# A hybrid pool/retention/MoE step on one core: the first tile of the output projection is turned inside the last head, the vector and tensor engines are reordered behind it, the last expert's waits are filled with idle products, and the first loads are reordered

## The chip, the cores and the metric

The kernel runs on one core of a Trainium2 chip. The metric is the device time in microseconds (us) of that core. The engines are TensorE (PE in the rows, its weight loads PEld), VectorE (DVE), ScalarE (ACT), GpSimd (POOL) and SyncE (SP), which here only issues transfers. L12 means line 12 of the kernel.

## What is computed

1032 tokens (1024 of one prompt, 8 samples of one token each) pass through one layer with D = 1024, all in float32:

```python
h = rmsnorm(x, g_mix)
u, q, k, v, ga, gb = split(h @ w_in)          # 512, 512, 512, 1024, 1024, 1024 columns
pool_out = pool_mixer(u, ...)                 # windowed means, then a product with w_pool
ret_out  = head_group_norm(retention(q, k, v, state))   # 4 heads, chunks of 128 tokens
mixed = sigmoid(ga) * pool_out + sigmoid(gb) * ret_out
x = x + mixed @ w_out
h2 = rmsnorm(x, g_ffn)
x = x + hier_moe(h2, ...)                     # 32 experts of width 256, 2 per token
y = rmsnorm(x, g_final)
```

The pool history and retention state of the prompt and of the 8 samples are outputs too.

## The kernel before

Every float32 product is split: an operand is rounded by ACT to a "high" tile (fp32r), DVE forms the remainder, the "low" tile, and PE makes three products, high by high, high by low, low by high (`three`, lines 844 to 846). So PE follows an ACT pass and a DVE pass over each operand.

**Front.** SP issues the loads by a list written out by hand: nine row tiles of x (`xall`), the pieces of the first head's weights (`raw`, three buffers, 256 KB a piece), and then the tables `cs` (rotation), `misc` (masks) and `hc` (head constants). Piece q waits until DVE has finished low piece q-3. The nine row tiles are normalised and turned by PE in three groups (`h_over`, L1731, six banks); the last two columns k of a group need a bank that DVE frees with the group's own first low parts. `low_group(g, ks)` (L1946) makes the low parts of group g; `normalise` (L163 to L167, L1939) scales three row tiles. DVE waits once for all three tables (`const_in[1]`, 48) before it copies the head constants (L2046) and rotates q and k (L2061 to L2064). The first nine products of head 0 are ordered by `FIRST`: (u, q, k) of the first third of the tokens, with `h_over(1)` ahead of the third product and `h_over(2)` ahead of the fifth.

**Heads.** For each head nine products of u, q, k, then nine chunks c. PE: `before(c)`, `project(c)` (gates and v), `attend(c-1)` (L1877 to L1889). DVE: scores, state update (L2114), and `finish` with `finish_rest`, the group norm of one chunk (L1997 to L2018). POOL adds and stores the result as `mixed_d` in HBM. Chunk 8 holds the samples: their states are loaded in four pairs through two buffers (`load_states`, SP), grown by PE (L1741, `grow`) and DVE (L2023, `update`), stored, and read by PE (L1749, `read`); this part, `attend_samples`, is laid between the first products of the next head. After head 3 there is no next head, and it stands in stage C.

**Stage C.** Tile t of `mixed` is loaded back (`mixed_in`), turned by PE (`mixed_over`, L857, into banks 0 and 1), split by ACT (L697) and DVE (`low_mixed`, L1057), and multiplied with w_out, eight row blocks k (`out_product`, L871), for nine tiles. The w_out blocks 0 to 2 are split during head 3, blocks 3 to 7 are loaded whole (`wo_raw`) and split after it by ACT (L486) and DVE (`low_wout_rest`, L492). From t = 1 on, the router runs between the products; its weights and two copies of g_ffn are loaded by SP after the last chunk's sum of POOL (`sum_done`), and PE's L943 waits for them. Each engine takes its list in order; nothing is scheduled at run time.

**Experts.** 32 experts, each: up products (24), a transpose (`a_over`, L1002), down products (12). The last expert has no successor to lay over its waits. `idle_products` is the name that the change gives to products whose result nobody reads; six of these already stand between stage C and the experts (L965).

## Time and profile before

| | us |
|---|---|
| median of 3 runs | 1060.94 (1058.55 to 1061.08) |
| the profiled execution's own time | 1059.97 |
| its span in the trace | 1058.2 |
| PE busy | 982.4 (93% of the span) |
| DVE busy | 739.5 (70%) |
| ACT busy | 443.4 (42%) |
| POOL busy | 217.7 (21%) |
| DMA moved | 190.24 MB |
| share of PE in the chain that ended last | 83% (DVE 8%, DMA 4%) |

Busy shares are means over stages with different limits, so they say only that PE is nearly always at work; where it isn't, and for whom it waits, stands in the waits and in the timeline of one stretch. The mean granted TensorE clock is 0.972 of full speed (full is 2.4 GHz, half is 1.2 GHz).

### The profile page before, as it was taken

The page shows a single profiled execution, that of the slowest core. Times are in us where ns is not written, and L with a number is a line of the kernel's source. Part 1 is how long each engine was busy: PE and PEld are TensorE (multiplying, and loading weights), DVE is VectorE, ACT ScalarE, POOL GpSimd, SP SyncE. Part 2 cuts the span into 40 slices and gives each one's busy share as a digit, 9 for nine tenths or more (in the row PEclk, how much of TensorE's full clock was granted, in tenths as well). Part 3 has the DMA queues.
Part 4 walks back from the last instruction along what each step waited for, and adds up shares of the span by engine and source line. Part 5 has one row for each costly group of instructions (what it writes and reads, how often), then busy time and mean ns, then how long its engine had stood idle before and what let it go on. Part 6 is the DMA issues. An engine that isn't in the chain of part 4 may idle for free.

```text
span 1058.2 us, 16461 instructions
## 1 busy us (share of the span) xinstructions
PE 982.4 (93%) x5342; PEld 845.9 (80%) x5343; DVE 739.5 (70%) x1616; ACT 443.4 (42%) x738; POOL 217.7 (21%) x223
## 2 busy tenths in 40 slices
PE   5799999999989999999997999978999999999970
PEld 4798888988879888898875888857888888888850
DVE  5584457855568555684556555669999999999955
ACT  6422113011130111301112221136899888898854
POOL 0001221012200122011220000012444443454310
PEclk9899999999999999999998999989999999999995
DMA  7610205111051110501016443269999999999828
GB/s 251 227 30 26 65 21 168 41 39 52 26 162 41 34 57 26 172 31 60 11 64 220 165 160 119 103 242 386 388 391 401 393 393 390 393 395 388 299 35 324
DMA packets 74727, 190.24 MB, mean 180 GB/s; under 512 B 12503, under 2 KB 47555, under 8 KB 62227
## 3 DMA queue, kind: packets, MB, share of 16 engines
q1 hardware_dynamic: 61403, 159.66, 39.9%
q0 software_dynamic: 13248, 29.62, 9.6%
q8 instruction: 41, 0.67, 0.3%
q14 instruction: 35, 0.29, 0.1%
HBM read 167.43 MB, written 38.68 MB: 195 GB/s over the span
## 4 chain that ended last, share of the span: by engine, by line
PE 83%; DVE 8%; DMA 4%; issue 2%; ACT 1%; SPq 1%; DVEq 0%; POOLq 0%; ACTq 0%
PE bank L1866 17%; PE bank L844 11%; PE bank L846 11%; PE bank L845 11%; PE bank L871 10%; PE bank L1867 9%; PE bank L982 3%; PE bank L901 1%; PE bank L1749 1%; PE bank L1889 1%; DMA raw<-in_w_in_dram 1%; PE bank L1881 1%; PE bank L1877 1%; DMA hc<-const_head_tables_dram 1%; DVE x L1355 1%
## 5 line engine op out<-in xcount | busy, mean ns | idle before, releaser
L1233 DVE TENSOR_TENSOR w_lo<-w,w_hi 128x1024 fp32r<-128x1024 f32 x128 | 150.3, 1215 | 0.2 <-DVE vec L1195 0.2
L733 ACT ACTIVATE w_hi<-w 128x1024 fp32r<-128x1024 f32 x128 | 129.7, 1068 | 2.9 <-PE bank L846 2.9
L1866 PE MATMUL bank<-wvg_hi,hT_hi 128*128 128x512 f32 x256 | 104.3, 407 | 0.0
L844 PE MATMUL bank<-w_hi,xT_hi 128*128 128x512 f32 x256 | 102.9, 402 | 1.3 <-issue 1.3
L1866 PE MATMUL bank<-wvg_lo,hT_hi 128*128 128x512 f32 x256 | 101.0, 395 | 0.0
L1866 PE MATMUL bank<-wvg_hi,hT_lo 128*128 128x512 f32 x256 | 100.7, 393 | 0.0
L846 PE MATMUL bank<-w_hi,xT_lo 128*128 128x512 f32 x256 | 100.3, 392 | 0.0
L845 PE MATMUL bank<-w_lo,xT_hi 128*128 128x512 f32 x256 | 99.7, 390 | 0.0
L844 PE MATMUL bank<-hT_hi,wuqk_hi 128*128 128x344 f32 x288 | 95.4, 331 | 4.4 <-ACT line L1656 4.1
L1697 ACT ACTIVATE v<-bank 128x256 f32<-128x256 f32 x32 | 12.3, 383 | 201.2 <-PE bank L1867 201.2
L2193 POOL TENSOR_TENSOR mixed<-onorm,pgate 128x256 f32<-128x256 f32 x36 | 37.8, 1050 | 278.6 <-DVE onorm L2018 278.6
L845 PE MATMUL bank<-hT_lo,wuqk_hi 128*128 128x344 f32 x288 | 92.9, 323 | 0.0
L846 PE MATMUL bank<-hT_hi,wuqk_lo 128*128 128x344 f32 x288 | 92.7, 322 | 0.0
L2114 DVE SCALAR_TENSOR_TENSOR state<-state,small,bank 128x256 f32<-128x256 f32 x28 | 13.5, 480 | 109.2 <-PE bank L1889 109.0
L1238 DVE TENSOR_TENSOR w_lo<-w,w_hi 128x1024 fp32r<-128x1024 f32 x64 | 75.6, 1222 | 20.0 <-ACT w_hi L740 20.0
L1415 POOL DMA_INDIRECT sum_d<-y,icol x28 | 45.5, 1624 | 138.1 <-ACT y L770 125.3
L1867 PE MATMUL bank<-wvg_hi,hT_hi 128*128 128x256 f32 x256 | 71.8, 281 | 0.0
L1867 PE MATMUL bank<-wvg_hi,hT_lo 128*128 128x256 f32 x256 | 71.8, 280 | 0.0
L1867 PE MATMUL bank<-wvg_lo,hT_hi 128*128 128x256 f32 x256 | 71.8, 280 | 0.0
L2182 POOL TENSOR_TENSOR sg<-sg,gn_b 128x256 f32<-128x256 f32 x36 | 26.7, 741 | 191.5 <-ACT sg L1699 184.7
L740 ACT ACTIVATE w_hi<-w 128x1024 fp32r<-128x1024 f32 x64 | 64.6, 1066 | 0.0
L844 PEld LDWEIGHTS bank<-hT_hi,wuqk_hi 128*128 128x128 f32 x288 | 55.0, 191 | 8.0 <-ACT line L1656 4.7
(256 smaller groups left out, 2397.6 us busy)
## 6 DMA issues: line engine op xcount, KB each, us to landing
w<-in_w_dram SPq DMA_DIRECT2D x96, 1024.0 KB
raw<-in_w_in_dram SPq DMA_DIRECT2D x60, 256.0 KB, 3.2
xall<-in_x_prompt_dram SPq DMA_DIRECT2D x8, 512.0 KB, 7.0
mixed_d<-mixed POOLq DMA_DIRECT2D x32, 128.0 KB, 3.2
sample_state<-in_state_ret_dram SPq DMA_DIRECT2D x16, 256.0 KB, 3.6
out_dram<-sample_state SPq DMA_DIRECT2D x16, 256.0 KB, 4.4
mixed_in<-mixed_d SPq DMA_DIRECT2D x8, 512.0 KB, 4.3
x_again<-in_x_prompt_dram SPq DMA_DIRECT2D x8, 512.0 KB, 3.5
```

Source lines behind the costliest of these rows:

```text
L733: act.activation(hi, whole_w, ACT.Copy).then_inc(S["up_hi"], 1)
L740: act.activation(hi, whole_w, ACT.Copy).then_inc(S["down_hi"], 1)
L844: pe.matmul(out, lhs[0], rhs[0], start=first, stop=False)
L845: pe.matmul(out, lhs[0], rhs[1], start=False, stop=False)
L846: return pe.matmul(out, lhs[1], rhs[0], start=False, stop=last)
L871: mm = pe.matmul(banks[4 - 2 * s + n][:, :], mT[s][xi][:, k, :], wo[k][wi][:, n * 512:(n + 1) * 512], start=(k == 0 and xi + wi == 0), sto ...
L1233: dve.tensor_tensor(lo, whole_w, hi, ALU.subtract).then_inc(S["up_lo"], 1)
L1238: dve.tensor_tensor(lo, whole_w, hi, ALU.subtract).then_inc(S["down_lo"], 1)
L1415: pool.indirect_dma_start(out=sum_d, out_offset=bass.IndirectOffsetOnAxis(ap=index, axis=0), in_=yb[s2][:, :], in_offset=None, bounds_chec ...
L1866: g = pe.matmul(gates, x[xi], wvg[wi][:, 1:3, k, :], start=first, stop=last)
L1867: m = pe.matmul(v[:, 0:DV], x[xi], wvg[wi][:, 0, k, :], start=first, stop=last)
L2193: pool.tensor_tensor(mixed[s][:, :], onorm[:, :], pgate[:, :], ALU.add).then_inc(S["sum_done"], 1)
```

## The change

Front: SP issues the last three row tiles ahead of weight pieces 3 to 5, and `hc` ahead of `misc`. DVE makes the first two low parts of group 1 before it waits for the tables.

Last head and stage C: tile 0 of `mixed` is loaded during head 3 (into the space of `raw`), turned right after the last `project` into banks 0 and 5, split by ACT before the samples' sigmoid and by DVE before `finish` of chunk 7. The samples' read of head 3 goes to bank 7, so that it no longer waits for chunk 7's norm. The w_out blocks 3 and 4 are loaded earlier, to other places. DVE's updates and w_out remainders, and PE's `last_samples`, `mixed_over(1)` and pieces of `out_product(0)`, are interleaved anew. In heads 0 to 2 the masked queries `qm` are made behind `finish` of chunk 7.

Last expert: four idle products ahead of its transpose and two behind it.

```diff
         rw = Region(nc, at_W, 2 * 3 * KT * (P + DV) * 4)
         wo = [[rw.place(f"wo_{n}{k}", [P, D], F32R) for n in ("hi", "lo")] for k in range(KT)]
-        wo_raw = [nc.alloc_sbuf_tensor_at(f"wo_raw{k}", [P, D], F32, offset=rw.where[f"wo_lo{k}"])
...
+        wo_raw = [nc.alloc_sbuf_tensor_at(f"wo_raw{k}", [P, D], F32, offset=at) for k, at in zip(range(3, KT), [
...
         h2T = [rc.place(f"h2T{i}", [P, KT, P], F32) for i in range(2)]
...
@@ -612,11 +616,14 @@

         def first_loads_c(sp, i):
             if i == 0:
+                sp.wait_ge(S["qk_ev"], after(6 * H))
+                sp.wait_ge(S["pool_ready"], after(H))
+                load_wout_rest(sp, range(3, 5))
+                sp.wait_ge(S["w_lo"], after(WOUT0 + 6))
+                load_mixed(sp, 0)
                 sp.wait_ge(S["v_mm"], after(9 * H))
-                load_mixed(sp, 0)
-                load_wout_rest(sp)
+                load_wout_rest(sp, range(5, KT))
             elif i == 1:
-                sp.wait_ge(S["qk_ev"], after(6 * H))
                 load_x(sp, 0)
                 load_mixed(sp, 1)
             elif i == 3:
...
+            s = t % 2
+            for b in range(2):
+                act.wait_ge(S["ct_mm"], after(2 * t + b + 1))
+                act.wait_ge(S["w_mm"], after(t - 1))
+                act.activation(mT[s][0][:, 4 * b:4 * b + 4, :].rearrange("p k n -> p (k n)"), turned_mixed(t, b),
+                               ACT.Copy).then_inc(S["m_hi"], 1)
+
...
-            high(0)
-            round_wout_rest(act, range(4, KT))
+            round_wout_rest(act, range(3, KT))
             for t in range(NT):
                 if t > 0:
...
+        def mixed_over(pe, t):
+            s = t % 2
+            for b in range(2):
+                if b == 0:
+                    pe.wait_ge(mi_in[s], 16 * (t // 2 + 1))
+                if t == 0:
+                    pe.wait_ge(S["sig_done"], after(9 * H - 1))
+                    pe.wait_ge(S["scm_done"], after(8 * H))
+                else:
+                    pe.wait_ge(S["m_lo"], after(2 * (t - 1) + b + 1))
+                for j in range(4):
+                    mm = pe.transpose(turned_mixed(t, b)[:, j * P:(j + 1) * P],
+                                      mi[s][:, (4 * b + j) * P:(4 * b + j + 1) * P], ident)
+                mm.then_inc(S["ct_mm"], 1)
+
...
             last_samples(1)
-            mixed_over(0)
+            pe.wait_ge(S["kz_ev"], after(9 * H))
+            out_product(0, range(0, 3))
             last_samples(3)
-            pe.wait_ge(S["kz_ev"], after(9 * H))
-            pe.wait_ge(S["scm_done"], after(8 * H))
-            out_product(0, range(3))
-            for n in range(4, 7):
-                last_samples(n)
-            mixed_over(1)
-            out_product(0, range(3, KT))
+            last_samples(4)
+            out_product(0, range(3, 5))
+            pe.wait_ge(S["sig_done"], after(9 * H))
+            mixed_over(pe, 1)
+            out_product(0, range(5, 7))
+            last_samples(5)
+            last_samples(6)
+            out_product(0, range(7, KT))
             for t in range(1, NT):
                 if t < CH:
-                    mixed_over(t + 1)
...
@@ -961,8 +974,12 @@
             pe.matmul(banks[7][:, TOTAL:TOTAL + NE], count_b[:, 1, :], before_b[:, NT, :], start=True, stop=True)\
                 .then_inc(S["count_mm"], 1)

-            for i in range(6):
-                pe.matmul(banks[3][:, 0:2 * P], ident, misc[:, 0:2 * P], start=True, stop=True)
+            def idle_products(n, bank):
+
+                for i in range(n):
+                    pe.matmul(bank[:, 0:2 * P], ident, misc[:, 0:2 * P], start=True, stop=True)
+
...
@@ -1026,7 +1043,9 @@
                     up(b, s % SLOTS, s % 2, range(5))
                     down(b - 1, (s - 1) % SLOTS, (s - 1) % 2)
                     up(b, s % SLOTS, s % 2, range(5, KT))
+                    idle_products(4, banks[0])
                     a_over(b, s % 2)
+                    idle_products(2, banks[0])
                     return
                 up(b, s % SLOTS, s % 2)
...
@@ -1462,15 +1481,15 @@
             load_piece(sp, 2, 0, 2)
             load_tile(4)
             load_tile(5)
-            for q in range(3, 6):
-                load_piece(sp, q, 0, q)
             load_tile(6)
             load_tile(7)
             sp.dma_start(xall[0:P - NB, CH, :], x_p[LAST:SEQ, :]).then_inc(rows_in[CH], 16)
             sp.dma_start(xall[P - NB:P, CH, :], x_s).then_inc(rows_in[CH], 16)
+            for q in range(3, 6):
+                load_piece(sp, q, 0, q)
             sp.dma_start(cs[:, :, :], c_cs).then_inc(const_in[1], 16)
+            sp.dma_start(hc[:, :, :], c_hc).then_inc(const_in[1], 16)
             sp.dma_start(misc[:, P:MISC], c_misc[:, P:MISC]).then_inc(const_in[1], 16)
-            sp.dma_start(hc[:, :, :], c_hc).then_inc(const_in[1], 16)
             sp.wait_ge(S["xt_mm"], after(2 * KT))
             for j in range(3):
                 col = (1536, 2560, 3584)[j]
...
+                            high_mixed(act, 0)
                         act.wait_ge(S["gates_sum"], after(h + 1))
...
+
+        def sample_bank(h):
+
...
-                        pe.wait_ge(S["o_used"], after(9 * h + 8))
-                        pe.matmul(banks[6][Q3:P, DV:2 * DV], ps32[:, :], wp[:, :], start=True, stop=True)
+                        if h == H - 1:
+                            pe.wait_ge(S["state_new"], after(8 * H))
+                        else:
+                            pe.wait_ge(S["o_used"], after(9 * h + 8))
+                        pe.matmul(sample_bank(h)[Q3:P, DV:2 * DV], ps32[:, :], wp[:, :], start=True, stop=True)
                     read(n - 3)
                     if n <= 4:
...
+                        if c == CH and h == H - 1:
+                            mixed_over(pe, 0)
...
             normalise(3, 6, 3)
+            low_group(1, range(0, 2))
             dve.wait_ge(const_in[1], 48)
             before_heads = steps.n

             def between_qk(n):

                 if n == 1:
-                    low_group(1, range(KT))
+                    low_group(1, range(2, KT))
                     normalise(6, 9, 4)
                 elif n == 2:
...
-                        dve.tensor_tensor(qm[:, :, :], qT[:, SEQ:NTOK].unsqueeze(2).to_broadcast([P, NB, 32]),
-                                          misc[:, QMASK:QMASK + NB * 32].rearrange("p (b j) -> p b j", b=NB), ALU.mult)
-                        dve.wait_ge(S["g_mm"], after(9 * h + 9))
-                        steps.do(dve.tensor_copy(sg[0][Q3:P, :], banks[1][64:Q3, :]))
                         dve.wait_ge(S["v_ev"], after(9 * h + 9))
                         dve.tensor_tensor(vs[0:32, :], banks[2][64:Q3, 0:DV], vs[64:Q3, :], ALU.subtract)\
                             .then_inc(S["kblk_done"], 1)
+                        dve.wait_ge(S["g_mm"], after(9 * h + 9))
+                        steps.do(dve.tensor_copy(sg[0][Q3:P, :], banks[1][64:Q3, :]))
                         dve.tensor_tensor(sg[0][Q3:P, :], sg[0][Q3:P, :], banks[1][Q3:P, :], ALU.add)\
                             .then_inc(S["gates_sum"], 1)
                     if c > 0:
                         grow_state(c - 1)
+                        if c == CH and last:
+                            low_mixed(dve, 0)
+                            sample_queries()
+                            update(h, 0)
+                            update(h, 1)
+                            low_wout_rest(dve, 0)
+                            low_wout_rest(dve, 1)
                         finish(h, c - 1)
                         finish_rest(h, c - 1)
+                        if c == CH and not last:
+                            sample_queries()
                 assert steps.n == per_head, steps.n

...
-            def lows(g):
-                low_wout_rest(dve, g)
-                if g == 0:
-                    low_mixed(dve, 0)
-            for g in range(4):
-                update(H - 1, g)
-                lows(g)
+            low_wout_rest(dve, 2)
+            update(H - 1, 2)
+            update(H - 1, 3)
+            low_wout_rest(dve, 3)
             finish(H - 1, CH)
             finish_rest(H - 1, CH)
             stage_c_dve(dve)

```

DVE at the joint of head 3 and stage C. Before, from the end of chunk 7's norm (L2014, L2018); L2023 is `update`, L492 a w_out remainder, L1057 `low_mixed(0)`:

```order
L2014 TENSOR_SCALAR onorm<-bank,small 128x256
L2018 TENSOR_TENSOR onorm<-onorm,sg_85 128x256
L2023 SCALAR_TENSOR_TENSOR sample_state_76<-sample_state_76,small,bank 128x512
L492 TENSOR_TENSOR wo_lo_117<-wo_raw_126,wo_hi_116 128x1024
L1057 TENSOR_TENSOR mT_lo_105<-bank,mT_hi_104 128x512 x2
L2023 SCALAR_TENSOR_TENSOR sample_state_77<-sample_state_77,small,bank 128x512
L492 TENSOR_TENSOR wo_lo_119<-wo_raw_127,wo_hi_118 128x1024
L2023 SCALAR_TENSOR_TENSOR sample_state_76<-sample_state_76,small,bank 128x512
L492 TENSOR_TENSOR wo_lo_121<-wo_raw_128,wo_hi_120 128x1024
L2023 SCALAR_TENSOR_TENSOR sample_state_77<-sample_state_77,small,bank 128x512
L492 TENSOR_TENSOR wo_lo_123<-wo_raw_129,wo_hi_122 128x1024
L492 TENSOR_TENSOR wo_lo_125<-wo_raw_130,wo_hi_124 128x1024
```

The changed kernel at the same joint, on DVE, from the samples' keys on; L1076 is `low_mixed(0)` now, L2055 `update`, L494 a w_out remainder, and L2029 the first instruction of chunk 7's norm:

```order
L2172 TENSOR_TENSOR kblk<-ks,misc 128x1024
L2175 TENSOR_TENSOR vs<-bank,vs 32x256
L2178 COPY sg_84<-bank 32x512
L2179 TENSOR_TENSOR sg_84<-sg_84,bank 32x512
L2150 SCALAR_TENSOR_TENSOR state<-state,small,bank 128x256
L1076 TENSOR_TENSOR mT_lo_105<-bank,mT_hi_104 128x512 x2
L2140 TENSOR_TENSOR qm<-qT,misc 128x256
L2055 SCALAR_TENSOR_TENSOR sample_state_76<-sample_state_76,small,bank 128x512
L2055 SCALAR_TENSOR_TENSOR sample_state_77<-sample_state_77,small,bank 128x512
L494 TENSOR_TENSOR wo_lo_117<-wo_raw_128,wo_hi_116 128x1024
L494 TENSOR_TENSOR wo_lo_119<-wo_raw_129,wo_hi_118 128x1024
L2029 TENSOR_TENSOR pgate<-bank,sg_85 128x256
```

Chunk 7's norm now stands behind two updates, two remainders and `low_mixed(0)`; behind it come remainder 5, the other two updates, remainders 6 and 7, and then the samples' norm as before.

PE at the same joint, before: `attend(7)`, the samples' `grow` (L1741), tile 0 turned (L857), the samples' pool product and first read (L1761, L1749), then `out_product(0)` (L871):

```order
L1877 MATMUL bank<-wp,line_69 128x256
L1881 MATMUL bank<-v_83,scm_89 128x256
L1885 MATMUL bank<-state,qx_74 128x256
L1889 MATMUL bank<-v_83,kz_87 128x256
L1741 MATMUL bank<-vs,kblk 128x256 x4
L857 MATMUL bank<-misc,mixed_in_108 128x128 x8
L1761 MATMUL bank<-wp,ps_96 32x256
L1749 MATMUL bank<-sample_state_76,qm 32x256 x2
L1741 MATMUL bank<-vs,kblk 128x256 x2
L871 MATMUL bank<-wo_hi_110,mT_hi_104 128x512 x2
```

The changed kernel on PE at this joint (L866 turns tile 0, L882 is `out_product(0)`):

```order
L866 MATMUL bank<-misc,mixed_in_108 128x128 x8
L1905 MATMUL bank<-wp,line_69 128x256
L1909 MATMUL bank<-v_83,scm_89 128x256
L1913 MATMUL bank<-state,qx_74 128x256
L1917 MATMUL bank<-v_83,kz_87 128x256
L1766 MATMUL bank<-vs,kblk 128x256 x4
L882 MATMUL bank<-wo_hi_110,mT_hi_104 128x512 x2
L882 MATMUL bank<-wo_lo_111,mT_hi_104 128x512 x2
```

The turning has moved ahead of `attend(7)`, and the pool product and the reads behind the first three blocks of `out_product(0)`.

## Rows read from the trace of the kernel before

**Rows 1.** Waits of PE over the span: who was waited for, us in total, times, longest.

```profile
PE bank L1731 <- DVE hT_lo L1946: 8.3, 3, 6.2
...
PE bank L1741 <- ACT sg L1705: 2.4, 1, 2.4
```

**Rows 2.** Stretches: us, busy of PE, PEld, DVE, ACT, POOL; clock; DMA share; GB/s.

```profile
13.00:20.00 7.00, 5.39 (x23) 4.70 (x22) 4.76 (x9) 6.53 (x15) 0.00 (x0) 1.00 0.53 176
...
561.90:566.00 4.10, 4.02 (x10) 3.18 (x11) 1.66 (x2) 1.46 (x2) 0.00 (x0) 0.50 0.85 324
716.00:990.00 274.00, 271.14 (x1341) 228.40 (x1340) 257.12 (x300) 242.33 (x343) 112.01 (x85) 1.00 1.02 393
```

**Rows 3.** Timeline of DVE in the front: start, length, instruction, [idle before <- releaser].

```profile
32.94 0.17 DVE L2046 COPY small<-hc 128x8 f32<-128x8 f32 x1 [6.44 <-DMA hc<-const_head_tables_dram]
...
35.06 4.29 DVE L1946 SCALAR_TENSOR_TENSOR hT_lo<-bank,small,hT_hi 128x384 fp32r<-128x384 f32 x8
...
40.12 2.08 DVE L1939 TENSOR_SCALAR xall<-xall,small 128x1024 f32<-128x1024 f32 x3
```

**Rows 4.** Timeline of PE in the front.

```profile
35.73 1.85 PE L1731 MATMUL bank<-misc,xall 128*128 128x128 f32 x6 [6.17 <-DVE hT_lo L1946]
37.23 0.64 PE L844 MATMUL bank<-hT_hi,wuqk_hi 128*128 128x344 f32 x1
...
45.88 0.32 PE L844 MATMUL bank<-hT_hi,wuqk_hi 128*128 128x344 f32 x1
46.35 2.13 PE L1731 MATMUL bank<-misc,xall 128*128 128x128 f32 x18
```

**Rows 5.** Timelines of ACT and of SP's queue in the front.

```profile
18.93 0.62 ACT L1579 ACTIVATE wuqk_hi<-raw 128x512 fp32r<-128x512 f32 x1
...
14.04 4.39 SPq L456 DMA_DIRECT2D raw<-in_w_in_dram  x3
```

**Rows 6.** Timeline of PE at the joint of head 3 and stage C.

```profile
550.37 0.59 PE L1881 MATMUL bank<-v,scm 128*128 128x256 f32 x2
...
568.22 1.05 PE L1749 MATMUL bank<-sample_state,qm 128*32 128x256 f32 x4
...
576.49 0.71 PE L871 MATMUL bank<-wo_hi,mT_hi 128*128 128x512 f32 x2
...
583.43 1.03 PE L857 MATMUL bank<-misc,mixed_in 128*128 128x128 f32 x8
...
586.21 0.22 PE L943 MATMUL bank<-misc,gffn 8*128 8x8 f32 x1
```

**Rows 7.** Timeline of DVE at this joint.

```profile
550.72 0.95 DVE L2138 TENSOR_TENSOR qm<-qT,misc 128x256 f32<-128x256 f32 x1
...
553.98 0.42 DVE L1997 TENSOR_TENSOR pgate<-bank,sg 128x256 f32<-128x256 f32 x1
...
562.34 1.21 DVE L492 TENSOR_TENSOR wo_lo<-wo_raw,wo_hi 128x1024 fp32r<-128x1024 f32 x1
...
575.35 0.43 DVE L1997 TENSOR_TENSOR pgate<-bank,sg 32x256 f32<-32x256 f32 x1
...
580.16 1.29 DVE L1057 TENSOR_TENSOR mT_lo<-bank,mT_hi 128x512 fp32r<-128x512 f32 x2
```

**Rows 8.** SP's queue at this joint.

```profile
582.50 1.60 SPq L632 DMA_DIRECT2D gffn<-in_g_ffn_dram  x1
```

**Rows 9.** Timeline of PE in the last expert.

```profile
1021.33 0.51 PE L1002 MATMUL bank<-misc,a 128*128 128x128 f32 x2 [1.92 <-DVE a L1250]
1022.79 0.50 PE L844 MATMUL bank<-w_hi,aT_hi 128*128 128x512 f32 x1 [0.96 <-DVE aT_lo L1256]
...
1027.01 0.39 PE L846 MATMUL bank<-w_hi,aT_lo 128*128 128x512 f32 x1
```

**Rows 10.** Landing of transfers in 0 to 75 us (issue, size, median us to landing).

```profile
raw<-in_w_in_dram SPq DMA_DIRECT2D x9, 256.0 KB, 3.4
```

**Rows 11.** The samples' states around the joint: landing of their transfers.

```profile
DMA to landing us min/median/max: 2.7/4.4/7.2
```

More of the change, by code:

```diff
@@ L207, in step_kernel @@
         wvg_raw = nc.alloc_sbuf_tensor_at("wvg_raw", [P, 3, KT, DV], F32, offset=at_vg)
+        at_raw = whole.at
         raw = [whole.place(f"raw{i}", [P, 512], F32) for i in range(3)]
@@ L476, in load_wout, with load_wout_rest @@
                 .then_inc(raw_in[q % 3], 16)
-        def load_wout_rest(eng):
-            for k in range(3, KT):
+        def load_wout_rest(eng, ks):
+            for k in ks:
                 eng.dma_start(wo_raw[k - 3][:, :], w_out[:, k, :]).then_inc(wo_in[k - 3], 16)
@@ L605, in load_x @@
             s = t % 2
+            if t == 1:
+                sp.wait_ge(S["w_lo"], after(WOUT0 + 8))
             if t >= 2:
@@ L685, in stage_c_sp, with turned_mixed, high_mixed @@
             sp.wait_ge(y_out, 16 * (NT + 1))
-        def stage_c_act(act):
-            act.wait_ge(S["v_mm"], after(9 * H))
-            round_wout_rest(act, range(3, 4))
-            def high(t):
-                s = t % 2
-                for b in range(2):
-                    act.wait_ge(S["ct_mm"], after(2 * t + b + 1))
-                    act.wait_ge(S["w_mm"], after(t - 1))
-                    act.activation(mT[s][0][:, 4 * b:4 * b + 4, :].rearrange("p k n -> p (k n)"), banks[b][:, :],
-                                   ACT.Copy).then_inc(S["m_hi"], 1)
+        def turned_mixed(t, b):
+            return banks[5 if t == 0 and b == 1 else b][:, :]
+        def high_mixed(act, t):
+            s = t % 2
[4 more added lines that the diff above has]
+                               ACT.Copy).then_inc(S["m_hi"], 1)
+        def stage_c_act(act):
             def x2_first_half(t):
@@ L721, in stage_c_act @@
                 if t < CH:
-                    high(t + 1)
+                    high_mixed(act, t + 1)
             x2_first_half(CH)
@@ L1712, in _ @@
             stage_c_act(act)
+        def sample_bank(h):
+            return banks[7 if isinstance(h, int) and h == H - 1 else 6]
         @block.tensor
@@ L1748, in read @@
                         b = 2 * g + i
[L1749 removed]
+                        mm = pe.matmul(sample_bank(h)[Q3:P, 0:DV], qm[:, b, :], sst[g % 2][:, i, :],
                                        start=(b == 0), stop=(b == NB - 1))
@@ L1995, in finish @@
                 dve.wait_ge(S["sum_done"], after(9 * h + c))
-                o = banks[6][r, 0:DV]
-                dve.tensor_tensor(pgate[r, :], banks[6][r, DV:2 * DV], sg[s][r, 0:DV], ALU.mult)\
+                bank = banks[6] if c < CH else sample_bank(h)
+                o = bank[r, 0:DV]
+                dve.tensor_tensor(pgate[r, :], bank[r, DV:2 * DV], sg[s][r, 0:DV], ALU.mult)\
                     .then_inc(S["pg_ready"], 1)
@@ L2009, in finish_rest @@
                 s = c % 2
-                o = banks[6][r, 0:DV]
+                o = (banks[6] if c < CH else sample_bank(h))[r, 0:DV]
                 newton_rsqrt(steps, dve, small[r, HALF:HALF + 1], small[r, GUESS:GUESS + 1],
```

25 lines of the change are left out of this document (10 added, 15 removed).

## The prediction, made before the changed kernel ran

> **What bounds the kernel now.** I read the page first: PE is busy for 93% of the span and carries 83% of the chain that ended last. Then the waits of PE [rows 1], then stretches around each wait [rows 2], then the timelines of each engine there [rows 3 to 9]. PE loses time at three places, and the change touches all three.
>
> Front. PE stands still for 6.17 us ahead of the last six turnings of group 1 and starts them at 35.73 [rows 4]. They need a bank that DVE frees with the first two low parts of this group, and DVE stands still itself, 6.44 us, until the head constants have landed; it goes on at 32.94, first with a rotation, and reaches the low parts at 35.06 [rows 3]. When PE starts again its clock is at half: from 35.73 to the next group at 46.35 it takes 10.6 us for 6 turnings and 48 products. Three products last 46.35 - 45.88 = 0.47 us and 18 turnings 2.13 us at full clock [rows 4], so at full clock that work is 48 x 0.157 + 6 x 0.118 = 8.25 us; 2.4 us are the clock.
>
> Joint of head 3 and stage C. PE waits 2.4 us for the samples' sigmoid [rows 1]; between 561.9 and 566.0 the granted clock is 0.50 [rows 2]; tile 1 of stage C starts at 583.43 [rows 6]. DVE is the slower one: it runs the samples' norm only at 575.35, behind all updates and remainders, and low_mixed(1) at 580.16 [rows 7].
>
> Last expert. PE waits 1.92 us and 0.96 us, starts the last twelve products at 1022.79, and the last one starts at 1027.01 [rows 9]: eleven steps in 4.22 us.
>
> **The change, part by part.** Front first. The two low parts now stand ahead of the tables' wait, so they depend on ACT's high parts and on PE's turning. PE went idle at 35.73 - 6.17 = 29.56 after 18 turnings of 2.13 us, so it started them at 27.4 [rows 4].
>
> The price of the reorder in SP's queue comes ahead of that. In 13 to 20 us the transfer engines are busy for 0.53 of the time, so 3.3 us lie idle [rows 2], since SP waits at piece 3 (issued at 14.04 [rows 5]) and the row tiles stand behind it. In the changed kernel the tiles, 1.5 MB, fill that gap. Piece 3 is then issued into a busy queue. A piece lands 3.4 us after its issue [rows 10] (17.4; ACT takes it at 18.93 [rows 5], no delay) if it passes the tiles; if it waits for them, 1.5 MB and its own 0.25 MB from about 15 us on, at 0.36 MB/us (an estimate: midway between the 324 and the 393 GB/s of [rows 2]), give 19.8, so 0.9 us late. I take 0.9, the dearer bound, since both come from one issuing queue. The Trainium skill, "DMA: Bandwidth & Descriptors", section on queues, rings and completion order, says that each transfer engine consumes one queue's descriptors in ring order. By that rule the sum has the 0.9 us; without it the front would give 0.9 us more. No row here shows a piece behind tiles.
>
> So PE starts group 1 at 28.3. Its column 0 is complete after 13 of 18 turnings, at 29.8; ACT's high part takes 0.5 (an estimate, a bit under DVE's), DVE's low part 4.29 / 8 = 0.54 [rows 3], the second one the same: 31.4. PE does its last six turnings by 32.1, with under 1 us idle, so I keep the clock full. The tables land 3.3 us earlier than 32.94, at 29.6, ahead of 31.4, so they no longer hold anybody. PE's third product starts at 32.1, the group after two products (7.55 us) at 39.7. DVE's own path: rotation 2.1 us, six low parts and the scaling of three tiles; that took from 35.06 to 40.12 + 2.08 = 42.2 with eight low parts [rows 3], so 6.1 us now: 31.4 + 2.1 + 6.1 = 39.6. Both reach 39.7 or so, against 46.35. I put 39.8, front **-6.5 us**. If the tables were as late as before, DVE would end at 32.94 + 2.1 + 6.1 = 41.1, and the front gives 5.2: the lower bound of this part. The upper is 7.4 (no delay of piece 3). Behind it head 0 is bound by PE, and everything is released by PE, so the gain travels on.
>
> Heads 0 to 2. `qm` (0.95 us [rows 7]) moves behind chunk 7's norm: the same DVE work ahead of the next head's remainders, a sigmoid earlier by 0.95. PE reads `qm` three products later. I price it at 0; if it did come onto the path, 3 x 0.95 = 2.9 us.
>
> Joint. PE turns tile 0 before `attend(7)`: 0.87 us (tile 2 takes 583.43 to 584.3, eight turnings [rows 6]). `attend(7)`, four steps of 0.43 [rows 6], then ends at 552.5 and `grow` at 553.1. The load of tile 0 is released by the last w_out piece of chunk 6, some 20 us earlier, so it is covered; cover gone, it would cost its landing, some 4 us [rows 11]. DVE: from 550.72 to 553.98 it does 3.26 us of sample work and state [rows 7]; without `qm`, plus 0.3 for ACT's v and a state product that comes 0.9 later: 553.5. `low_mixed(0)`, 1.29 [rows 7]: 554.8. PE waits 1.7 us for that, and then does 18 products. Five blocks of six took 576.49 to 583.43, 1.39 a block [rows 6]: 558.9. Pool product 0.43, read 1.0 [rows 6], grow 0.3 (an estimate: two single-pass products of the size that takes 0.43 in float32), read 1.0, grow 0.3: 562.0. Blocks 3, 4: 564.7; tile 1 turned: 565.6; block 5: 567.0.
>
> DVE after 554.8: `qm` 0.95, two remainders of 1.2 [rows 7], two updates of 0.7 (an estimate: half a remainder's columns): 559.6; chunk 7's norm, as long as 575.35 to 579.85, the samples' [rows 7], 4.4: 564.0; remainder 5 565.2; two updates 566.6 (their states are loaded after read 0 at 560.3 and read 1 at 561.6, landing in 2.7 to 4.4 [rows 11], so by 566 at the latest); remainder 6 567.8, remainder 7 569.0. PE takes block 6 from 567.8 to 569.2, then the last two reads, 571.2. The samples' norm starts there, at 571.2 and not 575.35: **-4.2 us** for everything behind it.
>
> Where the stall goes: PE finishes block 7 at 572.6, and the turning of tile 2 needs `low_mixed(1)`, which stands behind the samples' norm: 571.2 + 4.8 + 0.6 = 576.6. So a new wait of about 4 us appears there, probably with the clock at half behind it. Next L943 needs the router loads, which SP issues only after the samples' sum; the last one was issued at 582.50 for 1.60 [rows 8] and L943 ran at 586.21 [rows 6]. Both move with the norm, by 4.2, to 582.0; PE arrives at about 579.3 at full clock or 581.5 at half, so the clock is hidden in this wait. The bounds of this part: without the router's hold 583.43 - 576.6 = 6.8; with the clock at half between 554.8 and 562, where a block costs 1.39 more, some 3.5 us that the norm partly feels: 2.
>
> Last expert. A 256-column float32 product takes 0.43 at full clock (550.37 to the next step [rows 6]); four are 1.7 in a wait of 1.92, two are 0.87 in one of 0.96 [rows 9], so they delay nothing. With the clock kept full, eleven steps take 11 x 0.23 (six products of one block in 1.39 [rows 6]) = 2.5 instead of 4.2: **-1.7 us**, and 0 if the clock falls anyway; +0.5 if the fillers run at half and reach over. The stores and the last norms behind it shift as they are.
>
> Sum: 6.5 + 4.2 + 1.7 = 12.4 us. The trace's execution took 1059.97, 1.0 below the median 1060.94 and within the runs' 1058.55 to 1061.08. 1059.97 - 12.4 = **1047.6**.
>
> **The rivals.** (a) All three pay about as worked out: 1045 to 1050. Chance 0.62. (b) The joint gives only 0 to 2.2: the clock falls in the new gaps, or a state lands late. For it: PE has seen 0.50 here [rows 2], and a gap of 1.7 stays. Against: PE comes from the chunks' unbroken products. 1049.6 to 1051.8. Chance 0.15. (c) The front gives 4.5 or less, since pieces 3 to 5 land over 2 us later than I put them, and DVE's path, now equal to PE's, moves one to one: 1049.6 to 1052. Chance 0.09. (d) The expert stage takes the gain back: its transfers are at 1.02 of the time and 393 GB/s [rows 2]; were they its bound, PE would wait there for up to the 10.7 us that it comes earlier: 1058.3. Against: PE is busy for 271.1 of 274 us there, and the loads are released by PE and move with it. Chance 0.05. (e) More than I count, router loads landing early: 1043 to 1045. Chance 0.05. (f) Slower: the third update now stands ahead of remainders 6 and 7 and of the norm, and its state load waits for the store of the same buffer. The longest landing there is 7.2 [rows 11]; each us behind 565.2 costs one. It decides against the whole change only if it lands 15.6 us late, at 581: 1064. Chance 0.04, with all else that could go wrong.
>
> **How the numbers follow.** The forecast is (a). The measurement tells 0.3%, 3.2 us, from no change. Faster: (a), (b), (c), (e) = 0.91; same: (d) 0.05; slower 0.04. The range 1042.5 to 1054 holds (a), (b), (c), (e), with 2 us beyond the dearest of them for the estimates in the sum, and leaves out (d) and (f), 0.09.
>
> **What the changed profile would show.** PE's idle time ahead of the last six turnings of group 1 under 1 us, group 2 started at 39 to 41, and DVE's wait for the tables gone. `low_mixed(0)` at 553 to 555. The samples' norm at 571 less the front's gain, 564.7; a new wait of PE for `low_mixed(1)` of some 4 us, and L943 waiting for its transfer. The last twelve products 0.23 apart. Wrong would be: group 2 later than 42 (pieces or tables), the third update waiting for its load, or the granted clock at 0.50 in the last products.

## The result, and the profile after

The changed kernel takes 1052.4 us (median of 4 runs, 1050.46 to 1053.35), the kernel before 1061.01 beside it (median of 4 runs): ratio 0.992, 95% interval 0.990 to 0.994. That is faster, and 4.8 us slower than the 1047.6 of the forecast. The profiled execution took 1053.35 against 1059.97, 6.6 us less; its span fell from 1058.2 to 1051.5.

Where these 6.7 us of span lie, by the starts of the same instructions in both traces:

| stretch | before | after | gain |
|---|---|---|---|
| start to group 2 of the front | 46.35 | 44.79 | 1.6 |
| group 2 to the `gffn` turning (L943, now L956) | 539.86 | 536.78 | 3.1 |
| from there to the last up product | 432.81 | 432.03 | 0.8 |
| last up product to last down product | 7.99 | 6.40 | 1.6 |
| from there to the end | 31.2 | 31.5 | -0.3 |

The forecast had 6.5, 4.2, 0, 1.7 and 0, together 12.4; the traces are 5.7 short of that, and the first row carries 4.9 of it. The second row holds the heads too, but they took the same time in these two traces: 503.58 us before and 503.63 after, from group 2 to the end of the last head's last `project`. The 3.1 us are the joint's, from there to the `gffn` turning: 36.28 before, 33.15 after. The 0.8 us of the third row are not told from scatter: two experiments below that keep the old joint and the old last expert have 432.2 and 432.3 there.

PE's waits over the span, after, to be read beside [rows 1] (who was waited for, us in total, times, longest):

```profile
PE bank L921 <- DVE both_b L1149: 4.3, 1, 4.3
PE bank L851 <- DVE hT_lo L1976: 4.3, 1, 4.3
PE bank L866 <- DVE mT_lo L1076: 4.1, 1, 4.1
PE bank L1756 <- DVE hT_lo L1976: 3.3, 5, 1.5
```

The 6.2 us wait of the turnings for a low part is gone, as meant: the longest that is left, 1.5, belongs to group 0. But the second row is new: PE now waits 4.3 us inside a product of the front. The third is the new wait that the forecast placed behind the samples' norm.

The front of the changed kernel, timelines of PE, ACT, DVE and SP's queue (beside [rows 3 to 5]):

```profile
25.30 0.63 PE L851 MATMUL bank<-hT_hi,wuqk_hi 128*128 128x344 f32 x1 [4.25 <-DVE hT_lo L1976]
33.20 2.13 PE L1756 MATMUL bank<-misc,xall 128*128 128x128 f32 x18
36.11 0.33 PE L1756 MATMUL bank<-misc,xall 128*128 128x128 f32 x1 [0.78 <-DVE hT_lo L1976]
36.63 0.77 PE L1756 MATMUL bank<-misc,xall 128*128 128x128 f32 x5 [0.20 <-DVE hT_lo L1976]
44.79 2.14 PE L1756 MATMUL bank<-misc,xall 128*128 128x128 f32 x18
...
23.27 0.63 ACT L1598 ACTIVATE wuqk_hi<-raw 128x512 fp32r<-128x512 f32 x1 [3.72 <-DMA raw<-in_w_in_dram]
...
35.43 1.14 DVE L1976 SCALAR_TENSOR_TENSOR hT_lo<-bank,small,hT_hi 128x384 fp32r<-128x384 f32 x2 [4.64 <-ACT hT_hi L1618]
36.49 0.16 DVE L2078 COPY small<-hc 128x8 f32<-128x8 f32 x1
...
14.57 4.37 SPq L458 DMA_DIRECT2D raw<-in_w_in_dram  x3
```

Read it from ACT: piece 3 is issued at 14.57 and taken at 23.27, after a wait of 3.72 us for its transfer; before it was 18.93, without a wait [rows 5]. DVE's low parts and PE's first product hang behind it, and group 1 starts at 33.20. From there the front goes as forecast: 0.78 and 0.20 us idle ahead of the last six turnings, the tables there without a wait (36.49), and group 2 starts 11.6 us behind group 1, where 39.8 - 28.3 = 11.5 was put. Before, it was 46.35 - 27.4 = 19. Half a microsecond of the lateness belongs to this execution: SP issues piece 3 at 14.57 against 14.04 before.

The transfers of that stretch (columns as in [rows 2]):

```profile
0.00:14.50 14.50, 2.91 (x14) 2.86 (x16) 4.89 (x22) 7.95 (x16) 0.22 (x5) 1.00 0.85 283
14.50:17.00 2.50, 1.44 (x7) 1.03 (x5) 0.84 (x3) 2.04 (x5) 0.00 (x0) 1.00 1.07 375
17.00:19.00 2.00, 1.32 (x9) 1.14 (x10) 1.55 (x3) 1.97 (x6) 0.00 (x0) 1.00 1.01 217
19.00:21.00 2.00, 1.93 (x11) 1.34 (x9) 1.14 (x2) 0.56 (x2) 0.00 (x0) 1.00 1.09 225
21.00:23.00 2.00, 0.05 (x1) 0.00 (x0) 0.00 (x0) 0.00 (x0) 0.00 (x0) 1.00 1.16 300
...
24.00:30.00 6.00, 4.70 (x16) 4.73 (x17) 5.86 (x14) 5.82 (x11) 0.00 (x0) 0.50 0.61 244
```

The transfer engines are busy all the time from 14.5 on, PE does nothing from 21 to 25.3, and when it goes on its granted clock is 0.50, the lower level (1.2 GHz): from 25.30 to 30.02 it makes 16 products 0.29 us apart, where full clock has 0.157, and loses some 2 us by that.

The joint (beside [rows 6, 7]), timelines of PE, DVE and SP's queue:

```profile
553.10 0.70 PE L882 MATMUL bank<-wo_hi,mT_hi 128*128 128x512 f32 x2 [1.44 <-issue]
...
563.34 1.03 PE L866 MATMUL bank<-misc,mixed_in 128*128 128x128 f32 x8
...
567.41 0.74 PE L882 MATMUL bank<-wo_hi,mT_hi 128*128 128x512 f32 x2 [1.67 <-DVE wo_lo L494]
569.01 1.91 PE L1774 MATMUL bank<-sample_state,qm 128*32 128x256 f32 x8
576.60 1.94 PE L866 MATMUL bank<-misc,mixed_in 128*128 128x128 f32 x8 [4.08 <-DVE mT_lo L1076]
581.57 0.22 PE L956 MATMUL bank<-misc,gffn 8*128 8x8 f32 x1 [0.64 <-DMA gffn<-in_g_ffn_dram]
...
551.72 1.28 DVE L1076 TENSOR_TENSOR mT_lo<-bank,mT_hi 128x512 fp32r<-128x512 f32 x2
564.11 0.75 DVE L2055 SCALAR_TENSOR_TENSOR sample_state<-sample_state,small,bank 128x512 f32<-128x512 f32 x1 [1.70 <-DMA sample_state<-in_state_ret_dram]
565.47 0.75 DVE L2055 SCALAR_TENSOR_TENSOR sample_state<-sample_state,small,bank 128x512 f32<-128x512 f32 x1 [0.61 <-DMA sample_state<-in_state_ret_dram]
570.96 0.43 DVE L2029 TENSOR_TENSOR pgate<-bank,sg 32x256 f32<-32x256 f32 x1 [2.47 <-PE bank L1774]
...
554.09 1.05 SPq L1507 DMA_DIRECT2D out_dram<-sample_state  x2
561.41 1.01 SPq L1515 DMA_DIRECT2D sample_state<-in_state_ret_dram  x2
```

DVE waits 1.70 and 0.61 us for the third and fourth pair of states. SP could issue their loads only at 561.41, when the stores of the same buffers, issued at 554.09, had landed. This chain was there before the change, and longer:

```profile
569.20 0.75 DVE L2023 SCALAR_TENSOR_TENSOR sample_state<-sample_state,small,bank 128x512 f32<-128x512 f32 x1 [5.64 <-DMA sample_state<-in_state_ret_dram]
...
559.16 3.75 SPq L1488 DMA_DIRECT2D out_dram<-sample_state  x2
566.44 3.38 SPq L1496 DMA_DIRECT2D sample_state<-in_state_ret_dram  x2
```

The stores took the same 7.3 us before their loads could go. By these rows, the change gains here mostly because the first two updates stand ahead of chunk 7's norm, so the stores start 5.1 us earlier; 1.6 of that is the front's. PE waits 1.67 us for a remainder behind those late updates, and the samples' norm starts at 570.96: 4.39 us ahead of [rows 7], of which 1.6 come from the front.

The last expert (beside [rows 9]):

```profile
1013.83 1.89 PE L980 MATMUL bank<-misc 128*128 128x256 f32 x8
1015.91 0.51 PE L1019 MATMUL bank<-misc,a 128*128 128x128 f32 x2 [0.19 <-DVE a L1269]
1016.25 1.03 PE L980 MATMUL bank<-misc 128*128 128x256 f32 x4
1017.37 0.50 PE L851 MATMUL bank<-w_hi,aT_hi 128*128 128x512 f32 x1
...
1020.00 0.39 PE L853 MATMUL bank<-w_hi,aT_lo 128*128 128x512 f32 x1
```

The eleven steps take 2.63 us instead of 4.22, at full clock (granted 1.00 in 1017 to 1021).

### The profile page after: what moved, and what is told of

It is laid out like the page before. It is cut to its first block, busy times and chain, and to the rows that moved or that the text cites. A ratio compares the mean times of both kernels' runs of the same rounds, so it can differ in the third digit from the quotient of the medians.

```text
span 1051.5 us, 16481 instructions
## 1 busy us (share of the span) xinstructions
PE 980.3 (93%) x5354; PEld 845.5 (80%) x5355; DVE 736.6 (70%) x1616; ACT 443.3 (42%) x738; POOL 219.1 (21%) x223
## 4 chain that ended last, share of the span: by engine, by line
PE 85%; DVE 5%; DMA 5%; issue 2%; ACT 1%; SPq 1%; DVEq 0%; POOL 0%; POOLq 0%; ACTq 0%
PE bank L1894 17%; PE bank L851 12%; PE bank L853 12%; PE bank L852 12%; PE bank L1895 9%; PE bank L882 9%; PE bank L999 3%; DMA raw<-in_w_in_dram 2%; PE bank L1883 1%; PE bank L912 1%; PE bank L1917 1%; PE bank L1909 1%; PE bank L1905 1%; PE bank L1774 1%; PE bank L1913 1%
```

## The experiments

Each time is the median of several runs, and each ratio is to the kernel before on the same chip, with its 95% interval. Between the calls, the ratios compare better than the times.

**The front, four kernels on one chip** (before: 1059.79).

The kernel before with the two low parts alone:

```diff
             normalise(3, 6, 3)
+            low_group(1, range(0, 2))
             dve.wait_ge(const_in[1], 48)
...
-                    low_group(1, range(KT))
+                    low_group(1, range(2, KT))
```

> The kernel before with one edit: the first two low parts of group 1 stand ahead of the wait for the tables; queue, joint and last expert as before. Theory A (the edit of DVE's order pays by itself, and what took the gain away in the changed kernel is the weight pieces that landed late behind the row tiles): piece 3 is taken at 18.9 as before, PE's wait ahead of the last six turnings of group 1 falls from 6.17 us to under 1, the tables come at 32.9, rotation 2.1 and the rest of DVE's path 6.1 behind them, so group 2 starts at 41.1 instead of 46.35: -5.2 us, 1055. Rival B (the low parts were held by ACT or PE all along, so the front could give only the 1.5 us that it gave): 1059.4.

Measured: 1055.39, ratio 0.9945 (0.993 to 0.996). Group 2 starts at 42.60, 3.75 us earlier. The tables still hold DVE:

```profile
34.34 0.17 DVE L2047 COPY small<-hc 128x8 f32<-128x8 f32 x1 [1.10 <-DMA hc<-const_head_tables_dram]
```

They came 1.4 us later than in the trace of before, which is nearly the distance to the 41.1 expected. One part of A did not come: PE still waits 2.60 us ahead of the last six turnings, where under 1 was expected. DVE waits there for ACT's high parts, and ACT comes to them only at 31.49, behind its pass over the last row tile, for which it waits until 29.77. So the row tiles held the low parts as well as the tables did. On the order of DVE it is A: this edit alone gives more than the whole front of the changed kernel.

The changed kernel with pieces 3 to 5 ahead of tiles 6 to 8 again:

```diff
+            for q in range(3, 6):
+                load_piece(sp, q, 0, q)
             load_tile(6)
             load_tile(7)
...
-            for q in range(3, 6):
-                load_piece(sp, q, 0, q)
```

> The changed kernel with the queue of before at one place: pieces 3, 4 and 5 are issued ahead of tiles 6, 7 and 8 again. Theory A: piece 3 is taken at about 18.9 and not at 23.27, the tables land near 32.9 and bind DVE, group 2 starts at about 41.1 and not at 44.79: 3.7 us under the changed kernel, 1048.7. Rival B (the front is held by something else): within 1 us of the changed kernel's 1052.4.

Measured: 1047.61, ratio 0.9876 (0.986 to 0.990). ACT takes piece 3 at 18.72 without a wait, and group 2 starts at 41.34, 3.45 us earlier. PE waits 2.4 us ahead of the last six turnings, for the same reason as in the kernel above. The reorder of the queue costs the changed kernel 3.5 us by the traces and 4.6 by the ratios, and the two intervals do not meet.

The changed kernel with tile 6 alone ahead of the pieces:

```diff
             load_tile(6)
+            for q in range(3, 6):
+                load_piece(sp, q, 0, q)
             load_tile(7)
...
-            for q in range(3, 6):
-                load_piece(sp, q, 0, q)
```

> The changed kernel with tile 6 ahead of pieces 3 to 5, and tiles 7 and 8 behind them: the time in which the queue waited at piece 3 takes 0.5 MB instead of 1.5 MB. Theory A: piece 3 is late by about a third of 4.3 us at most (0 to 1.4), the tables land 1 to 1.4 us sooner than 32.9, group 2 starts at 39.9 to 41.1: 3.7 to 4.9 us under the changed kernel, 1047.5 to 1048.7. Rival B: 1052.4. Rival C (any tile ahead of piece 3 makes it late by the whole 4.3): 1052.

Measured: 1045.46, ratio 0.9855 (0.984 to 0.988). PE in the front, then a stretch of it:

```profile
30.41 0.33 PE L1756 MATMUL bank<-misc,xall 128*128 128x128 f32 x1 [0.78 <-DVE hT_lo L1976]
...
39.64 2.19 PE L1756 MATMUL bank<-misc,xall 128*128 128x128 f32 x18 [0.39 <-DVE xall L1969]
```

```profile
13.00:17.00 4.00, 1.84 (x8) 1.19 (x6) 1.73 (x5) 3.54 (x8) 0.00 (x0) 1.00 0.98 334
17.00:19.00 2.00, 1.95 (x9) 1.92 (x9) 1.44 (x4) 1.97 (x6) 0.00 (x0) 1.00 0.12 29
```

One tile fills the gap at piece 3 up to 17 us. Piece 3 is issued at 13.04 and lands within 4.8 us (3.4 in the kernel above), ahead of 18.52, when ACT comes to it, again without a wait. Group 2 starts at 39.64, close to the 39.8 of the prediction, but with another queue, so it doesn't bear out the price that was put on three tiles. Rival C is out: it is not any tile ahead of the piece, but more than the gap can take.

The changed kernel without its six products in the last expert:

```diff
-                    idle_products(4, banks[0])
                     a_over(b, s % 2)
-                    idle_products(2, banks[0])
```

> The changed kernel without the six products with an unused result in the last expert. The term of the prediction: the last twelve products start with the clock at half and take 4.2 us instead of 2.6, so +1.7 us over the changed kernel's 1052.4: 1054.1. Rival: the clock stays full without them, since the waits are only 1.9 and 1.0 us and the stage ahead is dense: +0.

Measured: 1052.46, ratio 0.9923 (0.991 to 0.994). The trace shows the clock's part as expected (0.69 in the last products), 7.79 us from last up to last down product:

```profile
1016.45 0.79 PE L851 MATMUL bank<-w_hi,aT_hi 128*128 128x512 f32 x1 [0.96 <-DVE aT_lo L1273]
1017.04 0.63 PE L852 MATMUL bank<-w_lo,aT_hi 128*128 128x512 f32 x1
...
1020.46 0.40 PE L853 MATMUL bank<-w_hi,aT_lo 128*128 128x512 f32 x1
```

The medians did not settle it, since the changed kernel was not among these four: its ratio in the other call, 0.9919, lies beside 0.9923. This trace has the changed kernel's front too, with piece 3 taken at 23.13 and group 2 at 44.49.

**The joint, four kernels on a second chip** (before: 1059.61). The stretch compared is that from the first `out_product` of tile 0 (L882) to L956; it leaves out the heads, which alone differ by up to 2.6 us between executions. It is 28.47 us in the changed kernel and 27.08 in the kernel with tile 6 first. The same joint has 27.52 and 27.91 in the two other kernels of the first chip and 28.65 in a second trace of the changed one, so 27.1 to 28.7 without any edit there. What varies is when the states land: DVE waits 0.69 us for them in the fastest and 2.31 in the changed kernel.

The changed kernel with two loads moved behind the sample stores:

```diff
-            elif i == 1:
+            elif i == 2:
                 load_x(sp, 0)
                 load_mixed(sp, 1)
```

> The changed kernel with one move in SP's queue at the joint: the loads of x_again and of the second mixed_in stand behind the first two stores of sample states, not ahead of them. Theory A (the third and fourth update waited 1.70 and 0.61 us for their states because the stores of the same buffers landed late behind other transfers): those waits fall under 1 us together, and the time from the start of group 2 to L956 falls from 536.8 us to about 535.7: -1 us, 1051.3. Rival B (the stores land late whatever stands ahead of them): the waits stay at 1.7 and 0.6.

Measured: 1050.56, ratio 0.9922 (0.990 to 0.995). The stretch is 26.78 us. Stores issued at 553.38 let the loads go at 558.31, after 4.9 us instead of 7.3, and of the waits 0.17 is left:

```profile
562.67 0.75 DVE L2055 SCALAR_TENSOR_TENSOR sample_state<-sample_state,small,bank 128x512 f32<-128x512 f32 x1 [0.17 <-DMA sample_state<-in_state_ret_dram]
```

Theory A for the stores: in the three traces with this order they let the loads go after 4.9 to 5.0 us, in the other eleven after 6.0 to 7.7. The stretch is 1.7 us under the changed kernel's, but only 0.3 under the fastest without the move, and the total doesn't show the gain: the changed kernel has 1050.34 in a later call on this chip.

The kernel with tile 6 first, and the low parts of tile 1 ahead of the samples' norm:

```diff
             low_wout_rest(dve, 3)
+            low_mixed(dve, 1)
             finish(H - 1, CH)
...
-                if t < CH:
+                if 0 < t < CH:
                     low_mixed(dve, t + 1)
```

> The kernel with tile 6 first, and the low parts of tile 1 moved ahead of the samples' norm on DVE, into the 2.47 us in which DVE waits for PE's reads. Theory A (L956 hangs on the router loads, which SP issues only behind the samples' sum; PE's wait for the low parts only hides in that): PE's wait of 4.1 us goes, a new one of about 4 us stands at L956 for its transfer, and the time from group 2 to L956, 535.5 us, shortens by 0 to 0.5: 1045.2. Rival B (the wait for the low parts is what holds stage C): -4 us, 1041.5.

Measured: 1047.09, ratio 0.9879 (0.986 to 0.990); nothing gained. The stretch is 29.19 us, 2.1 above the kernel with tile 6 first and not 0 to 0.5 below it, with DVE waiting 2.94 us for states where that kernel had 0.69. The wait has moved as A says:

```profile
566.99 1.04 PE L866 MATMUL bank<-misc,mixed_in 128*128 128x128 f32 x8
571.16 0.66 PE L901 MATMUL bank<-misc,x 128*128 128x128 f32 x4 [1.73 <-DVE x L1182]
576.30 0.27 PE L956 MATMUL bank<-misc,gffn 8*128 8x8 f32 x1 [4.49 <-DMA gffn<-in_g_ffn_dram]
```

The same with the router loads early as well:

```diff
             elif i == 3:
                 load_mixed(sp, 2)
                 load_x(sp, 1)
+                sp.wait_ge(S["skv_mm"], after(4 * H))
+                sp.dma_start(gffn_b[:, :], g_ffn[0:1, :].to_broadcast([P, D])).then_inc(route_in, 16)
...
         def stage_c_sp(sp):
             sp.wait_ge(S["sum_done"], after(9 * H))
-            sp.dma_start(gffn_b[:, :], g_ffn[0:1, :].to_broadcast([P, D])).then_inc(route_in, 16)
...
```

> As the kernel with the early low parts, and the four router loads are issued behind the last product of the samples' state growth instead of behind the samples' sum. Theory A: nothing then holds PE but the sum over tile 0 (add_x), which DVE reaches right behind the samples' norm; L956 runs some 4.6 us sooner than in the kernel with tile 6 first: 1040.9. Rival B (DVE or ACT bind in tile 0's router and take it back): 1043 to 1045.5.

Measured: 1041.2, ratio 0.9837 (0.981 to 0.986). Both waits are gone; PE waits for the sum alone, and the stretch is 23.75 us, 3.3 under the kernel with tile 6 first, though DVE waited 2.1 us for states again:

```profile
569.18 0.66 PE L902 MATMUL bank<-misc,x 128*128 128x128 f32 x4 [1.70 <-DVE x L1183]
569.76 0.22 PE L957 MATMUL bank<-misc,gffn 8*128 8x8 f32 x1
```

The kernel before with the front of the kernel with tile 6 first, and nothing else:

> The kernel before with the front alone: first two low parts of group 1 ahead of the tables' wait, tile 6 ahead of pieces 3 to 5, head constants ahead of the masks; joint and last expert as before. Theory A (the parts add): group 2 starts at 39.6 as in the kernel with tile 6 first, -6.7 us: 1053.2; and the joint and the expert stage then account for the other 5.5 to 7.7 us. Rival B (part of what is won in the front shows only together with the joint): above 1055.

Measured: 1052.6, ratio 0.9935 (0.991 to 0.996). Group 2 starts at 39.51, and the parts add: 7.0 us for a good front. The same front with the changed joint and last expert, 1045.46, is another 7 below by the medians and 8.5 by the ratios, more than the 4.7 that the table gives for these two stretches. The intervals of the two ratios are 3.9 us apart at the least, so they allow the 4.7, and no trace shows where more would come from. From the end of the last `project` to the `gffn` turning, the three traces with the old joint have 34.1 to 36.5 us and the five with the changed joint and no edit there 31.8 to 33.3.

**All together, four kernels on that chip** (before: 1060.01). Tile 6 first, loads behind the sample stores, early low parts, early router loads:

> The changed kernel with all that paid so far: tile 6 ahead of pieces 3 to 5, x_again and mixed_in behind the first sample stores, low parts of tile 1 ahead of the samples' norm, router loads early. If the parts add, the 1.09 and 0.99 us that DVE waited for states in the kernel with early router loads fall under 1 together, PE's wait of 1.47 us for a remainder falls with them: 1.2 us under that kernel, 1040, ratio 0.982. Rival: the reads wait for something else there, 1041.2.

Measured: 1040.72, ratio 0.9829 (0.980 to 0.985), the lowest median of the study: 19 us under before by the medians (18 by the ratio), where the change itself has 8.6. DVE's waits for states are 0.31 and 0.42, PE's for the remainder is gone, and the stretch is 22.39 us, 1.4 under the kernel with early router loads. Against that kernel the total is not shown to be faster (0.9829 against 0.9837), and from the `gffn` turning to the last up product it is 1.6 us longer (433.68 against 432.12).

The same without the six products:

> The same without the six products with an unused result in the last expert. The trace of the changed kernel without them showed 7.79 us from the last up product to the last down product against 6.40 with them: +1.4 us over its partner. Rival, for which the medians of that pair spoke (1052.46 against 1052.4 in another call): the stretch behind, with its stores and loads, takes it back, +0.

Measured: 1043.34, ratio 0.9845 (0.982 to 0.987). From last up to last down product 7.78 us against 6.40. The medians, 2.6 us apart, have the sign of the 1.4 in the traces, while their intervals overlap, and the heads alone are 2.6 us longer in this trace. The step itself is clear over all traces: 6.39 to 6.44 us in the nine traces with the products, and 7.72 to 8.64 in the five without them, three of which have the old last expert.

> The changed kernel once more, beside the others on one chip: 0.992 of before. If the trace of its front is again with piece 3 taken near 23.3 and group 2 near 44.8, the lateness is of the order in the queue and not of one execution.

Measured: 1050.34, ratio 0.9916 (0.989 to 0.994). Here too the piece is late:

```profile
22.42 0.63 ACT L1598 ACTIVATE wuqk_hi<-raw 128x512 fp32r<-128x512 f32 x1 [3.36 <-DMA raw<-in_w_in_dram]
```

Group 2 starts at 44.52. In all four traces with this order of the queue, piece 3 is taken at 22.4 to 23.3 and group 2 starts at 44.5 to 44.8. The stretch at the joint is 28.65 us, with a wait of 2.23 for the states.

The kernel with tile 6 first and the router loads early, low parts where they were:

> The kernel with tile 6 first, and of the joint only the four router loads early; the low parts of tile 1 stay behind the samples' norm. Theory A (two things hold PE in turn, the low parts and the router loads, and each hides the other): PE's wait of 4.1 us for the low parts stays, L956 no longer waits for a transfer, and nothing is gained against the kernel with tile 6 first, -0 to -0.5 us: 1045.2. Rival B (the router loads alone were the bound): 1041.

Measured: 1044.51, ratio 0.9862 (0.984 to 0.989):

```profile
569.59 1.17 PE L867 MATMUL bank<-misc,mixed_in 128*128 128x128 f32 x8 [4.11 <-DVE mT_lo L1077]
574.09 0.23 PE L957 MATMUL bank<-misc,gffn 8*128 8x8 f32 x1
```

A again: 27.30 us for the stretch against 27.08. Neither edit gives anything alone (0.9879 and 0.9862 against 0.9855 for the kernel with tile 6 first). Both together give 3.3 us of the stretch; by the medians on this chip they are 5.9 us under the early low parts alone and 3.3 under the early router loads alone.

## Why the prediction was right, and where its size was off

Faster, by three gains, and inside the range: right. But 1047.6 was 4.8 us too low, and the 1045 to 1050 of the forecast (a) did not hold. The step that failed is one term of the front; the range held it because it was made to hold rival (c), which came.

**Front, -6.5 put, -1.6 (again: -1.8) measured.** The mechanism held: behind group 1 the wait of 6.17 us, the half clock and the wait for the tables all went as worked out. The mis-sized term is the price of the queue: "so 0.9 us late. I take 0.9, the dearer bound". Piece 3 was taken 4.3 us later than before (3.5 in the second trace of the changed kernel), and PE then went on at half clock for 16 products, some 2 us that the sum had at nothing. So group 1 started at 33.20 and not at 28.3.

The trace of before had the better row. "No row here shows a piece behind tiles" holds for the rows that were printed, not for that trace: its first three pieces were issued at 3.2 to 4.8 us, behind three and four row tiles. In us from issue to landing, these three took:

```profile
DMA to landing us min/median/max: 7.2/7.5/8.6
```

The 3.4 us of [rows 10] are the median over nine pieces, six of them issued into an idler queue. With 7.5 to 8.6, piece 3 would have been put at 22.1 to 23.2 in this trace, and it was taken at 23.27.

The bytes were counted rightly: 4.1 MB moved by 14.5 us (14.5 x 283 GB/s) of the 5.6 MB issued, so 1.5 MB stood ahead of piece 3, and with its own 0.26 the sum is through at 20.6 by the rates of the rows above. The piece was usable at 23.27, when 2.5 MB had moved: as much as the tiles, all three pieces and some 0.2 MB of the next table. So the term lacked two things: the rate fell to 217 to 225 GB/s at a busy share of 1.01 to 1.09 when, by that sum, the last tile and the pieces moved, and the landing of one transfer is not the time at which its bytes are due by the sum. Which transfer engine was last, and why, was not looked at and stays open.

The Trainium skill, "DMA: Bandwidth & Descriptors", section on queues, rings and completion order, has each transfer engine consume one queue's descriptors in ring order. By that rule each engine comes to the piece's bytes behind the tiles'. The trace agrees, as far as it shows it: the piece landed 8.7 us after its issue and not 3.4. The rule gives no time.

So 19.8 was the best case of a piece behind tiles, not the dearer bound. The lower bound of the front, 5.2, was too high as well: it left out that ACT passes over the last row tiles ahead of group 1's high parts, and with the old queue the low parts alone gave 3.75. Rival (c) named exactly this place and had a chance of 0.09; that was too little, since all of group 0 hangs on this piece. Its 1049.6 to 1052 ended just short of the 1052.4, as the joint gave a little less too.

**Joint, -4.2 put, -3.1 measured.** The turning inside the last head, the full clock in 561 to 566 (granted 1.00), PE's wait of 1.44 us ahead of 553.10 (put: 1.7), the low parts at 551.72 (put 553.5, less the front's 1.6), the new wait of 4.08 (put: some 4) and L956 bound by its transfer (0.64; in the other traces of this joint 0 to 0.39, so PE and the transfer come there almost together) all came as written. Only the states came later: "landing in 2.7 to 4.4, so by 566 at the latest" counted the loads' landing, and not the stores' that they wait for. Rival (f) names this store and its 7.2 us, but the sum left it out, though the trace of before had a wait of 5.64 us by just that. Moving two loads behind the stores brings the stores' landing from 6.0 to 7.7 us down to 5; how much of the stretch that gives, 0.3 to 1.9 us, hangs on how late the states were without it. Of rival (b), the fall of the clock in the gap of 1.7 us did not happen; its other half, "or a state lands late", did, with 1.1 us. The masked queries, priced at 0 in heads 0 to 2, cost nothing that shows: 503.63 us against 503.58.

**Last expert, -1.7 put, -1.6 in the trace**, with and without the products 1.4 apart in two pairs of traces. The products delay nothing: the first of the twelve starts 3.77 us behind the last up product, before and after, and the gain lies in the eleven steps behind it. The medians agree in sign only.

**Rivals (d) and (f)** did not come: the expert stage moved as a whole, and the third update's wait of 1.70 us was far from the 15.6 that (f) needed.

## What to carry to other kernels

A queue that idles at a waiting transfer can be given other work only up to what is through before that transfer is needed: here, against the old order, one tile of 0.5 MB brought group 2 forward by 1.7 us, and three set it back by 3.5. Where two waits stand in a row behind one event (here low parts and router loads behind the samples' norm), look at both before moving either: each alone gave nothing, both together 3.3 us. When a load waits for the store of its own buffer, the store's landing is the term to price, and what is issued ahead of the store belongs to it. And a median over a whole queue can hide the one row that is asked for: look up the landing of the transfers that stand where the new one will stand.

## What the runs showed of the hardware

A 256 KB piece issued behind 1.5 MB of row tiles took 8.7 us until ACT could use it, although by the sum of bytes it was through 2.7 us sooner. Pieces behind tiles landed in 7.2 to 8.6 us at the start of the trace of before; the two issued from 14.04 on, with the queue waiting at them and few bytes left ahead, landed in 3.0 to 3.4. The effective rate in such a mix was 217 to 225 GB/s at a busy share of 1.01 to 1.09, against 375 at 1.07 just before: the share tells that engines are busy, not that they move much. And the heads alone, the same instructions, took 506.2 to 508.8 us from execution to execution (group 2 to the first product of stage C); in one pair the longer one had a second wait of 0.7 us and a clock of 0.97 around 300 to 350 us. The rest of that difference was not traced.
